# A two-layer decoder step on eight cores: separate programs for even and odd cores, weight slots given per step, band attention merged to 128 keys

### What is the reference?

```python
def band_attention(q, kk, vv, sinks, key_valid):   # a block of 128 queries, 256 keys
    s = jnp.einsum('nqkgd,njkd->nkgqj', qg, kk).astype(jnp.float32) * (HEAD_DIM ** -0.5)
    band = (kj > qi) & (kj <= qi + WINDOW)          # exactly 128 of the 256 keys per query
    s = jnp.where(mask, s, -jnp.inf)
    m = jnp.maximum(jnp.max(s, axis=-1, keepdims=True), sink)
    e = jnp.exp(s - m)
    p = e / (jnp.sum(e, axis=-1, keepdims=True) + jnp.exp(sink - m))
    o = jnp.einsum('nkgqj,njkd->nqkgd', p.astype(vv.dtype), vv)

def conv_mixer(h, conv_prev, mk, mv, w_in, w_conv, w_out):
    z = h @ w_in                                    # b, c, u and the memory queries
    ext = jnp.concatenate([conv_prev, c * u], axis=1)
    conv = sum(w_conv[k] * ext[:, k:k + t] for k in range(CONV_WIDTH))
    out = jnp.concatenate([b * conv, cross_attention(qm, mk, mv)], axis=-1) @ w_out

# per layer:  x = x + mixer(rmsnorm(x));  x = x + (silu(h @ w_gate) * (h @ w_up)) @ w_down,  h = rmsnorm(x)
```

### What does the change do?

- Cores get one of two programs, chosen by the parity of the core's number. An even core has the first half of a prompt and the 8 samples that its pair had (1024 + 64 columns, no halo); an odd core has the second half with 130 tokens ahead of it (1154 columns), no samples, and stores the memory keys and values.
- Weight slots are given step by step, in place of item by item. The even program has 7 and the odd one 6 slots in the common pool in place of 5; the weights of the second convolution step go to three early slots of their own; passes name all their weights at once.
- A band unit has no mask matmuls. VectorE copies, under a predicate, the score of key j of the previous block over that of key j of the current block where j > query; so 128 columns hold the 128 keys in the band. Maximum, exponential, scaling and transposes work on 128 columns. After the transposes two products with 0/1 masks part the weights again into current and previous block.
- In layer 1 the band units of the first four head pairs come first, then memory and sample units in turn, then the rest; the sample caches have two buffers; the units run on into the second part of the output projection. A unit's scores take a pair of banks of one tensor, and the weighted result takes a bank of the dense pool.

```diff
-TOK = 1192
-HALO, MAIN, SAMP = 8, 136, 1160
-TA = [(0, 400), (400, 800), (800, TOK)]
-TB = [(HALO, 400), (400, 800), (800, TOK)]
-T1 = [(136, 488), (488, 840), (840, TOK)]
+EVEN = Core("e", 1088, [(0, 364), (364, 728), (728, 1088)], [(0, 364), (364, 728), (728, 1088)], [(0, 364), (364, 728), (728, 1088)], 0, 0, 8, 7)
+ODD = Core("o", 1154, [(0, 386), (386, 770), (770, 1154)], [(2, 386), (386, 770), (770, 1154)], [(130, 472), (472, 814), (814, 1154)], 2, 130, 0, 6)
...
-        self.pools = {"G": [0, 1, 2, 3, 4, 5], "S": [4, 5], "N": [6, 7]}
+        self.pools = {"G": [0, 1, 2, 3, 4, 5], "S": [4, 6], "N": [6, 7]}
...
         if self.every:
             self.cnt += n
-            if self.cnt >= self.every and self.attend():
-                self.cnt = 0
+            while self.cnt >= self.every:
+                self.cnt -= self.every
+                if not self.attend():
+                    self.cnt = 0
...
-            self.take(("T", q), 6)
+            self.take(("T", q), 3)
         if v is not None:
-            self.take(("PV", v), 7)
+            self.take(("PV", v), "G")
...
-    for c in range(12, 16):
-        l1_q(c)
-    p.pools["G"], p.pools["S"] = [0, 1, 5], [2, 3, 4]
-    p.load_feed(order, 15)
-    for c in range(12):
-        l1_q(c)
+    order = [band(0, jp, i) for jp in range(2) for i in range(8)]
+    for i in range(8):
+        order += xs[i:i + 1] + xb[i:i + 1]
+    order += [band(0, 2, i) for i in range(8)] + sg[0]
+    half = len(order)
+    order += [band(1, jp, i) for i in range(8) for jp in range(3)] + sg[1]
...
+    for c in (0, 1):
+        l1_q(c)
+    p.load_feed(order, 12 if even else 16)
+    for c in (2, 3, 12, 13, 14, 15, 4, 5, 6, 7, 8, 9, 10, 11):
+        l1_q(c)
     p.until(half - 1)
     p.half = p.n0 + half - 1
+    p.every = 15
     pass1(1, T1)
-    p.until(len(order))
-    p.every = 0
-    pass2(1, T1, "b")
+    p.pools["G"], p.pools["N"] = [0, 1], [2]
+    def att_over():
+        p.until(len(order))
+        p.every = 0
+        p.pools["G"], p.pools["N"] = [0, 1, 3, 4, 5], [6, 7]
+    sweep(("p2", 1), ("ffn", 1), T1, 6, ws, att_over)
...
+def slots_of(core):
+    s = {}
+    for i in range(core.slots):
+        s["c%d" % i] = ("RS", 4096 * i)
+    for i, o in enumerate(RC_Y):
+        s["y%d" % i] = ("RC", o)
...
+    for i in range(len(p.steps)):
+        while qi < len(p.weights):
+            pool, k = p.weights[qi]
...
+            s = min((s for s in names if fam(s) in POOLS[pool]), key=lambda s: free[s])
+            if free[s] + (3 if free[s] >= 0 and i < p.first[k] else 0) >= i:
                 break
...
-                    e.matmul(bt[hf][:, :].rearrange("p (a b) -> p a b", a=2), lhsT=identb[:], rhs=maskb[:, var:var + 1, :].to_broadcast([128, 2, 256]), start=True, stop=False)
-                        i = e.matmul(bt[hf][:, jj * 256:jj * 256 + 256], lhsT=bigA[p0:p1, c0 + jj, t0:t0 + 128], rhs=KT[p0:p1, gp, k0:k0 + 256], start=False, stop=jj == 1)
+                            i = e.matmul(bt[hf][:, jj * 256 + o:jj * 256 + 256], lhsT=bigA[p0:p1, c0 + jj, t0:t0 + 128], rhs=KT[p0:p1, gp, lo + o:lo + 256], start=True, stop=True)
...
+                    for hd in range(4):
+                        i = e.transpose(out=turnb[:, hd * 128:hd * 128 + 128], in_=Es[n % 3][:, hd, :], identity=identb[:])
...
+                    if u["i"] or MAIN > HALO:
+                        done(e.copy_predicated(cur, cmask.to_broadcast([128, 4, 128]), S[:, :, 0:128]), "dve_merge", ("merge", n))
...
+                    done(e.tensor_reduce(out=s_[:, 0:4], in_=cur, axis=AX.X, op=ALU.max, negate=True), "dve_stat", ("red", n))
...
-            if kind in ("self", "mem"):
-                i = e.tensor_copy(out=PT[:, :], in_=turnb[:, :])
+                if kind == "self":
+                    T = turnb[:, 0:512].rearrange("p (a b) -> p a b", a=4)
+                    i = tt(PT[:, 0:512].rearrange("p (a b) -> p a b", a=4), T, qmask.to_broadcast([128, 4, 128]), ALU.mult)
+                    if u["i"] or MAIN > HALO:
+                        i = tt(PT[:, 512:1024].rearrange("p (a b) -> p a b", a=4), T, pmask.to_broadcast([128, 4, 128]), ALU.mult)
...
+    programs = [program(EVEN), program(ODD)]
+    def both(name, e):
+        with nc.If(e.partition_id() & 1):
+            engines, m = programs[1]
+            engines[name](e, Waits(e, m, True))
+        with nc.Else():
+            engines, m = programs[0]
+            engines[name](e, Waits(e, m, True))
```

More of the change, by code:

```diff
@@ L86, in __init__, with use @@
         self.pending = []
-    def item(self, name, loads=(), pool="c"):
-        self.items.append(dict(name=name, loads=[(pool, k) for k in loads], steps=[]))
+    def use(self, pool, keys):
+        self.weights += [(pool, k) for k in keys]
     def step(self, *s):
-        self.items[-1]["steps"].append(s)
+        self.steps.append(s)
         return s
@@ L178, in run, with make_plan @@
             self.apply(*self.pending.pop(0))
-def make_plan():
-    p = Plan()
+def make_plan(core):
+    p = Plan(core)
+    even = core.ns > 0
+    TA, TB, T1 = core.ta, core.tb, core.t1
     for ti in range(3):
@@ L206, in conv_tile, with conv @@
         p.dense(("cb", ci, ti), 16, ("cin", ci))
[L208 to L209 removed]
+    def conv(ci, pool="c"):
+        p.use(pool, cwin(ci))
         p.step("cbegin", ci)
@@ L223, in mem_v @@
             for hv in range(2):
-                p.entry("stg%d" % l, 4 - l, ("mv", l, mt, hv))
-                p.step("mout", ("mv", l, mt, hv))
-    p.item("start")
+                if not even:
+                    p.entry("stg%d" % l, 4 - l, ("mv", l, mt, hv))
+                    p.step("mout", ("mv", l, mt, hv))
     p.step("start")
-    p.item("first", [("cin", 36 + h) for h in range(4)] + cwin(0), pool="ce")
+    p.use("ce", [("cin", 36 + h) for h in range(4)] + cwin(0))
     norm_now(("n0", 0))
@@ L238, in make_plan @@
     p.step("cend", 0)
-    p.item("consts")
     p.step("consts")
     p.pools["G"] = [0, 1, 2, 3]
-    conv(1)
-    p.item("mem0_norm")
+    conv(1, "y")
     norm_now(("m0",))
     for ci, hs in ((2, (0, 1)), (3, (2, 3))):
-        p.item("mk0", [("wmk", 0, h) for h in hs])
+        p.use("c", [("wmk", 0, h) for h in hs])
         for h in hs:
@@ L272, in pass1, with sweep @@
     def pass1(l, TL):
+        p.use("c", [("wo1", l, d) for d in range(16)])
         for d in range(16):
-            p.item("p1_%d_%d" % (l, d), [("wo1", l, d)])
             for ti in range(3):
                 p.dense(("p1", l, d, ti), 10, ("wo1", l, d))
-    def sweep(kind, nid, TL, nk, weights):
+    def sweep(kind, nid, TL, nk, weights, after=None):
         for ti in range(3):
@@ L288, in sweep @@
                 p.pending += [(nid + (ti,), c) for c in range(16)]
[L290 to L297, removed]
+            if after and ti == 0:
+                after()
     def ffn(l, TL, pool, nid, mids):
@@ L311, in ffn @@
             ws = [("wd", l, f0 + k) for k in range(nf)]
-            p.item("down%d_%d" % (l, gi), ws, pool)
+            p.use(pool, ws)
             sweep(("dn", l, gi), nid if gi == 5 else None, TL, nf, ws)
     pass1(0, TB)
-    pass2(0, TB, "a")
+    ws = [("wo2", 0, k) for k in range(6)]
+    p.use("a", ws)
+    sweep(("p2", 0), ("ffn", 0), TB, 6, ws)
+    p.run(len(p.pending))
     def mem1_step(k):
         def add():
-            p.item("mem1")
             for i in range(2):
@@ L331, in mem1_v @@
     def mem1_v():
-        p.item("mv1", [("wmv", 1, h) for h in range(4)], "f0")
+        p.use("f0", [("wmv", 1, h) for h in range(4)])
         mem_v(1)
@@ L338, in make_plan @@
     ffn(0, TB, "f0", ("n1",), mids)
-    p.item("l1_k", [("awin", 0), ("awin", 1)])
+    p.use("c", [("awin", k) for k in range(4)])
     p.run(len(p.pending))
+    p.pools["G"] = [0, 1, 2]
     p.step("caches")
@@ L346, in make_plan @@
     p.step("kout")
-    p.item("l1_v", [("awin", 2), ("awin", 3)])
-    for bi in range(10):
+    for bi in range(core.nk + (1 if even else 0)):
         p.dense(("v", bi), 16, ("awin", 2), ("awin", 3))
@@ L353, in l1_q @@
         w = ("awin", 8 + c if c < 12 else c - 8)
-        p.item("q%d" % c, [w])
+        p.use("c", [w])
         for ti in range(3):
             p.dense(("q", c, ti), 16, w)
-        if c in (5, 11):
+        if c in (5, 11) and even:
             p.step("qs", c // 6)
         p.opened.add("q%d" % c)
-    for c in range(12, 16):
-        l1_q(c)
-    p.item("l1_feed")
-    p.pools["G"], p.pools["S"] = [0, 1, 5], [2, 3, 4]
-    xb = [dict(kind="mem", l=1, t0=MAIN + 128 * i, gate="q15", banks=2) for i in range(8)]
@@ L373, in make_plan @@
[L373 to L376, removed]
-    p.load_feed(order, 15)
-    p.step("pre", xs[0]["n"])
-    for c in range(12):
+    xb = [dict(kind="mem", l=1, t0=core.main + 128 * i, gate="q15") for i in range(8)]
+    xs = [dict(kind="smem", l=1, s=s, gate="q15") for s in range(core.ns)]
+    band = lambda gp, jp, i: dict(kind="self", i=i, gp=gp, jp=jp, gate="q%d" % (6 * gp + 2 * jp + 1))
```

(220 more changed lines are left out.)

1505 lines of the change are left out of this document (697 added, 808 removed).

### What does the profiler show before the change?

How to read it: one execution, slowest core, us unless ns; L and a number is a source line. 1 busy time by engine, 2 the same in 40 slices (tenths; PEclk the granted TensorE clock), 3 DMA queues, 4 the chain that set the end, 5 groups by cost and what they waited for, 6 DMA issues and landing times.

```text
span 3095.6 us, 49576 instructions; the slowest of 8 cores (3079.7 to 3095.6 us)
## 1 busy us (share of the span) xinstructions
PE 2966.5 (96%) x18996; PEld 1803.3 (58%) x18996; DVE 975.6 (32%) x1996; ACT 504.9 (16%) x1393; POOL 471.7 (15%) x730
## 2 busy tenths in 40 slices
PE   6899999999999999999999888999999999999997
PEld 2455555555556555555555554556666666666665
DVE  2323333641220301213115156655313131211216
ACT  3212210300001010000013245433000000000013
POOL 0012311000000010000100278750000001010000
PEclk9999999999999999999999999999999999999999
DMA  7463336334245083431622331262442616253423
GB/s 176 84 106 59 69 62 104 60 67 93 56 82 103 15 156 55 71 66 28 109 42 39 70 57 28 35 116 55 76 75 39 112 28 118 47 97 68 81 50 113
DMA packets 78676, 229.50 MB, mean 74 GB/s; under 512 B 9536, under 2 KB 26464, under 8 KB 78432
## 3 DMA queue, kind: packets, MB, share of 16 engines
q0 software_dynamic: 58320, 200.11, 37.3%
q1 hardware_dynamic: 20128, 26.22, 2.7%
HBM read 415.24 MB, written 12.12 MB: 138 GB/s over the span
## 4 chain that ended last, share of the span: by engine, by line
PE 90%; DMA 4%; issue 2%; POOL 2%; DVE 1%; ACT 1%; DVEq 0%; SPq 0%; ACTq 0%; POOLq 0%
PE bank L610 86%; DMA sb_rs<-conv_w_in 2%; POOL sb_rc L1232 1%; PE bank L738 1%; DMA sb_ra<-w_out_b 1%; DMA sb_rc<-cmk 1%; PE bank L682 1%; DMA sb_rx<-xe 1%; ACT sb_rc L813 1%; PE bank L628 0%; PE bank L705 0%; PE bank L632 0%; ACT sb_rn L813 0%; DVE sb_rx L982 0%; PE bank L649 0%
## 5 line engine op out<-in xcount | busy, mean ns | idle before, releaser
L610 PE MATMUL bank<-sb_ra,sb_rs 128*128 128x352 bf16 (+3 forms) x5264 | 984.4, 326 | 28.0 <-DMA sb_rs<-conv_w_in 22.2
L610 PE MATMUL bank<-sb_rb,sb_rs 128*128 128x392 bf16 (+2 forms) x4080 | 748.2, 326 | 2.0 <-DMA sb_rs<-attn_w_in 2.0
L610 PEld LDWEIGHTS bank<-sb_ra,sb_rs 128*128 128x128 bf16 x5264 | 516.4, 99 | 365.1 <-issue 53.7
L979 DVE TENSOR_TENSOR sb_rx<-sb_rx,bank 128x352 f32<-128x352 f32 (+2 forms) x768 | 416.0, 543 | 457.5 <-PE bank L610 448.7
L610 PEld LDWEIGHTS bank<-sb_rb,sb_rs 128*128 128x128 bf16 x4080 | 399.4, 99 | 262.8 <-issue 8.8
L610 PE MATMUL bank<-sb_rb,sb_rc 128*128 128x392 bf16 (+3 forms) x2672 | 499.4, 325 | 0.0
L813 ACT ACTIVATE sb_rc<-bank 128x352 f32<-128x352 f32 (+6 forms) x352 | 163.2, 471 | 1927.4 <-PE bank L610 1923.9
L610 PEld LDWEIGHTS bank<-sb_rb,sb_rc 128*128 128x128 bf16 x2672 | 261.4, 98 | 170.7 <-issue 0.2
L610 PE MATMUL bank<-sb_ra,sb_rc 128*128 128x352 bf16 (+2 forms) x1696 | 335.8, 318 | 0.0
L1232 POOL TENSOR_SCALAR sb_rc<-sb_rc,sb_st 128x256 bf16<-128x256 bf16 (+1 forms) x276 | 248.5, 914 | 189.2 <-DVE sb_st L1021 75.1
L979 DVE TENSOR_TENSOR sb_ra<-sb_rc,bank 128x392 bf16<-128x392 f32 (+1 forms) x132 | 74.7, 566 | 629.7 <-PE bank L610 629.7
(11 more groups left out here) (126 smaller groups left out, 1335.5 us busy)
## 6 DMA issues: line engine op xcount, KB each, us to landing
sb_rs<-w_up POOLq DMA_DIRECT2D x59, 512.0 KB, 6.6
sb_rc<-w_gate POOLq DMA_DIRECT2D x39, 512.0 KB, 10.0
sb_rs<-conv_w_in POOLq DMA_DIRECT2D x38, 512.0 KB, 9.2
sb_rs<-w_down POOLq DMA_DIRECT2D x36, 512.0 KB, 5.1
sb_rc<-w_down POOLq DMA_DIRECT2D x29, 512.0 KB, 5.1
sb_rs<-w_gate POOLq DMA_DIRECT2D x23, 512.0 KB, 9.1
sb_rc<-w_up POOLq DMA_DIRECT2D x22, 512.0 KB, 12.4
sb_rb<-w_gate POOLq DMA_DIRECT2D x21, 512.0 KB, 7.1
```

Source lines behind the costliest of these rows:

```text
L610: i = e.matmul(out, lhsT=lhs(k), rhs=rhs(k), start=k == 0, stop=k == n - 1)
L979: return e.tensor_tensor(out=out, in0=a, in1=b, op=op)
```

### How long did it take before?

| | before |
|---|---|
| median of the runs | 3099.02 us |
| the profiled execution | 3097.13 us, span of its slowest core 3095.6 us |
| the eight cores | 3079.7 to 3095.6 us, mean granted TensorE clock 0.981 to 0.983 |
| TensorE matmul busy | 2966.5 us, 96% of the span, 18,996 matmuls |
| TensorE weight load (overlaps) | 1803.3 us, 58% |
| VectorE / ScalarE / GpSimd busy | 975.6 / 504.9 / 471.7 us |
| chain that ended last | PE 90%, DMA 4%, issue 2%, POOL 2%, DVE 1% |

### Faster or slower?

New time over old: 0.9669, so faster.

The kernel takes 2995.54 us in the median where it took 3099.02: ratio 0.9669, 95% interval [0.9641, 0.9698]. The ratio compares the undisturbed executions alone (3095.6 and 3099.0 us before, 2993.6 to 2995.8 us after), since in the others the cores of a die ran at a lower clock. The time is 0.5 us above the upper end of the range, less than the executions differ among themselves, but 43 us above the time forecast. The two programs do not end together.

A forecast was written before the change was run, and what follows sets the result against it. The prediction took TensorE to bound the kernel, with slack only in layer 1's attention stage. Its terms summed as 3099 - 119 - 35 + 10 = 2955 us; it forecast 2952 us, range 2920 to 2995.

The forecast's parts named there:

- Columns: Both programs stream about 280,000 fewer matmul columns on TensorE, all on the path: 119 us saved at 0.423 ns each.
- even sum: Columns the even program (1088 tokens throughout) saves by streaming fewer tokens through its tiles: about 219,000.
- Waits and clock: TensorE's waits for conv weights (22 us), sample caches (21 us) and GpSimd's scaling (13 us) shrink; with the clock, 35 us saved.
- VectorE's extra: Layer 1's attention: each band unit costs VectorE 0.69 us more, 33 us in all; 10 us added to the kernel's time.
- The way to no gain: Masked copy costs several times the reduction, VectorE paces all 48 band units, stage takes 100 us more: about 3055 us.

### Why was the forecast too low?

The forecast added up columns removed (119 us), waits and clock given back (35 us) and VectorE's extra work (10 us lost), to a gain of 144 us. The slowest core gained 102 us. Term by term, on the even program, which ends last:

**Columns: right.** The forecast priced a column streamed by a matmul at 0.423 ns and counted about 280,000 fewer; the traces have 285,000 fewer on the even program. (Its even sum should read 215,000 by its own factors and not 219,000, 2 us of difference.) In the three parts with next to no idle time (output projection and feed-forward of layer 0, feed-forward of layer 1) the even program streams 162,000 columns fewer, 69 us at that price; these parts went from 2176.8 to 2107.9 us, 68.9 us less. Apart from the samples the split is balanced: with them left out of layer 1's attention and units fed as on odd cores, the even program ended at 2916 to 2922 us, beside 2919 to 2926 us on the odd cores. The Trainium skill, page "TensorE: Matmul & The Clock Gate", section "Back-to-back issue gap", gives N / 2.4 + 2.5 ns as the gap of an isolated matmul of N columns at full clock, and says that it over-counts in a stream of large ones. Here the formula fits the stream as well: 300 us / 1955 = 153.5 ns at a mean of 362.7 columns, for which it gives 153.6.

**Waits and clock: the step that failed.** The forecast said that more weight slots, two cache buffers and half the scaling would give back 35 us. The first two did what was said: TensorE no longer waits for conv weights or sample caches, and the part up to layer 0's output projection lost 42 us, of which 27 are columns (64,000 at 0.423 ns). The third did not: TensorE's waits on GpSimd's scaling went from 16 to 31 us, and 18 us of waits on VectorE's products came in. The forecast had no term for how the attention units are spaced between the dense matmuls, though the change altered that spacing on even cores. For layer 1's attention with its output projection, what is left of its sum is about 33 us less (23 for columns, 20 for waits and clock, less 10 for VectorE); the even program took 8 us more there. Its attention stage (from VectorE's last addition of layer 0 to its first of layer 1's output projection) went from 272.7 to 282.2 us, TensorE's idle time in it from 40.8 to 55.2 us, and the granted clock stayed at 0.89 to 0.90. On odd cores the same stage fell to 208.4 us, at a clock of 0.99, and the whole program gained 170 us, 51 more than its columns are worth; there waits and clock gave back more than the forecast said.

**The main cause** is the pace at which the even program feeds attention units: one every 12 dense matmuls, where a dense group has 16, so every third group is followed by two units with nothing between them. The kernel before and the odd program feed one unit after each group. TensorE then reaches the transposes of a unit before GpSimd has scaled it, or before VectorE's products have emptied the transpose bank of the unit ahead, and stands up to 3.8 us in front of dense work that was ready; behind that longest stall a group of 16 matmuls took 4.96 us at a granted clock of 0.51, where the group before the stall took 2.60 at 1.00. While units were fed between the query projections, 11 of 47 came directly behind another, and 32.8 of TensorE's 40 us of waits lie in those 11.

Two runs show the cause. With the one number 12 set to 16 for even cores the kernel took 2963 us (ratio 0.958), 33 us less and 8 us above the forecast's sum of 2955. The stage took 248.6 us at the same VectorE and GpSimd work (130 and 129 us), and its part between query projections ran at clock 1.00 with 15 us of idle time instead of 40.6 at 0.90. With 16 set to 12 for odd cores, which have no samples, their stage grew by 22 us, and they ended 22 us later. Of the 33.7 us that the even stage lost at 16, 19.6 are idle time, and 14.1 are busy time at the same number of matmuls (1673 and 1675), at a mean clock of 0.92 instead of 0.89.

**What is left of the even stage** is the price of eight memory and eight band sample units in it: 248.6 us with them, 217.8 without, both at pace 16. Most of it is run-off, that is, units for which no dense group is left. Behind the last query group the stage takes 36 us with the samples and 9 us without, so 27 of the 31 us lie there; the 35.9 us of run-off ran at a clock of 0.57.

**VectorE's extra: priced too high per unit, near in total, and not the cause.** The forecast priced a band unit at 0.69 us more on VectorE. The masked copy took 0.695 us, as estimated from the reduction, but a masked product of 512 columns took 0.42 us and not 0.69, so a unit costs 0.692 + 0.695 + 2 x 0.420 = 2.227 us instead of 2 x 0.686 + 0.691 = 2.063, 0.16 us more. VectorE is busy for 130 of 282 us in the stage, so its load does not set the length; what counted was when its results, and GpSimd's, are asked for. With 256 keys and mask matmuls put back the kernel took 3020 us (ratio 0.9769), 25 us more than with the merge to 128 keys. In the stage the merge saved 15 to 16 us of busy time and added 3.5 us of idle time on an even core and 8.5 on an odd one. That is near the 10 us that the forecast took off; that the extra work on VectorE is the reason was not shown. The way to no gain that the forecast named, a masked copy several times as dear, did not happen.

### What carries over to other kernels?

When units with a long chain over several engines are threaded between dense matmul groups, price their spacing in TensorE's order as well as their work. Here two feeds with nothing between them stalled TensorE although VectorE and GpSimd were busy under half of the time, and the clock fell with it. So read the feed's number against the size of a group when pricing a change (12 against 16 cost 33 us here, 1.1% of the kernel), and price each program of a split by itself, since the slowest decides.

### What was not expected of the hardware?

- In the profiled execution, with all eight cores in dense matmuls (2300 to 2500 us), the granted clock is 1.00 on each of them, and on even cores a matmul of 362.7 columns takes 153.5 ns. The Trainium skill, page "TensorE: Matmul & The Clock Gate", section "Seeing it yourself", says to budget 1.95 GHz for sustained dense matmul on all cores. At that rate 362.7 columns would take an estimated 186 ns, so the measurement decides against it for this execution.
- A VectorE product of two bf16 operands, one in PSUM, took 0.42 us for 512 columns, while a reduction or a masked copy of 512 f32 columns took 0.69 us.
